# A hybrid block on 8 cores: single-pick last batches, an ending by halves, and another order of the weight loads

## The edit

It does five things. The query weights of heads 0 to 2 are queued right behind the output weights, ahead of mods 13 and 14; the last mod (15) is queued behind the sub-keys; heads 3 and 4 come behind it, heads 5 to 7 last. Mods 0 and 1 are queued one tile or two earlier. VectorE does mods 9 to 13 one place earlier each, so that two, not three, stand behind the first gate rows. In the pick loop, `weights` of a batch stands behind the product and the routing step of the batch's last pick, instead of behind the first product of the next batch; picks 126 and 127 are batches of one. The end works on each half of the columns: the square of the first half starts when TensorE has finished the first bank, the product with the row is made ahead of the inverse deviation, and one instruction for each half scales and adds.

```diff
--- before.py
+++ after.py
@@ -378,6 +378,7 @@
         weight_done = sem("weight_done")
         diag_done = sem("diag_done")
         f_mm = sem("f_mm")
+        f_half = sem("f_half")
         f_ssq = sem("f_ssq")
         f_ms = sem("f_ms")
         f_std = sem("f_std")
@@ -450,7 +451,15 @@
         MODB = 8
 
         BATCH = 2
-        BATCHES = NPICK // BATCH
+        BATCHES = NPICK // BATCH + 1
+
+        def picks(b):
+
+            if b >= BATCHES - 2:
+                return range(NPICK - BATCHES + b, NPICK - BATCHES + b + 1)
+            return range(b * BATCH, (b + 1) * BATCH)
+
+        last_picks = {picks(b)[-1]: b for b in range(BATCHES)}
         PER_HEAD = TOPK // BATCH
 
         block = ctx.enter_context(nc.Block())
@@ -494,10 +503,15 @@
                 load_tile(i)
             sp.wait_ge(ones_set, 1)
             sp.dma_start(macc[0:1].rearrange("p a n -> p (a n)"), io["b_rows"]).then_inc(brow_in, 16)
-            for m in range(ADAS):
-                for i in range(6 + 2 * m, 8 + 2 * m):
+            for m in range(2):
+                load_mod(m)
+                load_tile(6 + m)
+            for m in range(2, ADAS):
+                for i in range(4 + 2 * m, 6 + 2 * m):
                     load_tile(i)
                 load_mod(m)
+            for i in range(12, 14):
+                load_tile(i)
 
             for i in range(14, 18):
                 load_tile(i)
@@ -517,16 +531,24 @@
             for k in range(0, KD, 2):
                 sp.dma_start(w_out[:, k:k + 2], io["w_out"][k * P:(k + 2) * P, :].rearrange("(k p) n -> p k n", p=P))\
                   .then_inc(wout_in[k // 2], 16)
-            for m in range(EARLY + ADAS, NADA):
+
+            def load_wq(h):
+                sp.dma_start(wq[h], io["wq_t"][h]).then_inc(wq_in[h], 16)
+
+            for h in range(3):
+                load_wq(h)
+            for m in range(EARLY + ADAS, NADA - 1):
                 load_mod(m)
-            sp.dma_start(wq[0], io["wq_t"][0]).then_inc(wq_in[0], 16)
 
             sp.wait_ge(biased, HEADS)
             sp.dma_start(keys_sb, io["keys_t"]).then_inc(keys_in, 16)
-            for h in range(1, PH):
-                if h == 4:
-                    sp.wait_ge(out_mm, HEADS)
-                sp.dma_start(wq[h], io["wq_t"][h]).then_inc(wq_in[h], 16)
+            load_mod(NADA - 1)
+            load_wq(3)
+            load_wq(4)
+
+            sp.wait_ge(out_mm, HEADS)
+            for h in range(5, PH):
+                load_wq(h)
             for half in range(NH):
                 sp.wait_ge(out_done, half + 1)
                 cols = slice(half * HALF, (half + 1) * HALF)
@@ -775,8 +797,7 @@
                                      start=True, stop=True).then_inc(s_mm, 1)
 
             def add_rows(b):
-                for i in range(BATCH):
-                    n = b * BATCH + i
+                for n in picks(b):
                     pe.wait_ge(diag_done, n + 1)
                     pe.wait_ge(uv_in[n % PAIR_BUFS], 16 * (n // PAIR_BUFS + 1))
                     if n == 0:
@@ -786,6 +807,8 @@
                         last = nc.tensor.matmul(bank(F_BANKS + h), diag[n % DIAGS],
                                                 uv_buf[n % PAIR_BUFS][:, D + h * HALF:D + (h + 1) * HALF], start=(n == 0),
                                                 stop=(n == NPICK - 1))
+                        if n == NPICK - 1 and h == 0:
+                            last.then_inc(f_half, 1)
                     last.then_inc(f_mm, 1)
 
 
@@ -980,15 +1003,15 @@
 
             def diagonals(b):
                 act.wait_ge(weight_done, b + 1)
-                for n in range(b * BATCH, (b + 1) * BATCH):
+                for n in picks(b):
                     if n >= DIAGS:
                         act.wait_ge(f_mm, n - DIAGS + 1)
                     nc.scalar.activation(diag[n % DIAGS], ident[:], ACT.Copy,
                                          scale=weight[:, n:n + 1]).then_inc(diag_done, 1)
 
             def gelus(b):
-                cols = slice(b * BATCH, (b + 1) * BATCH)
-                act.wait_ge(dot_done, (b + 1) * BATCH)
+                cols = slice(picks(b)[0], picks(b)[-1] + 1)
+                act.wait_ge(dot_done, picks(b)[-1] + 1)
                 nc.scalar.activation(gelu[:, cols], dots[:, cols], ACT.Gelu_apprx_tanh).then_inc(gelu_done, 1)
 
             copy_queries(0)
@@ -1014,10 +1037,14 @@
                 gelus(b)
             diagonals(BATCHES - 1)
             nc.scalar.activation(spare[:, 2:3], eps[:], ACT.Sqrt)
+            act.wait_ge(f_half, 1)
+            nc.scalar.activation(prod[:, 0:HALF], bank(F_BANKS), ACT.Square, accum_out=ssq[:, TT + 2:TT + 3]).then_inc(f_ssq, 1)
             act.wait_ge(f_mm, NPICK)
-            nc.scalar.activation(prod, banks(F_BANKS), ACT.Square, accum_out=ssq[:, TT + 2:TT + 3]).then_inc(f_ssq, 1)
+            nc.scalar.activation(prod[:, HALF:], bank(F_BANKS + 1), ACT.Square, accum_out=y_rest[:, 0:1]).then_inc(f_ssq, 1)
+            act.wait_ge(f_ssq, 2)
             act.wait_ge(f_ms, 1)
-            nc.scalar.activation(std[:, TT + 2:TT + 3], std[:, TT + 2:TT + 3], ACT.Sqrt).then_inc(f_std, 1)
+            nc.scalar.activation(std[:, TT + 2:TT + 3], y_rest[:, 0:1], ACT.Sqrt, bias=y_rest[:, 1:2],
+                                 scale=1.0 / D).then_inc(f_std, 1)
 
 
         @block.gpsimd
@@ -1211,6 +1238,8 @@
             for g in range(1, PAIRS + 1):
                 if g < PAIRS:
                     biased_scores(2 * g)
+                if g == 1:
+                    add_mod(EARLY)
                 copy_probs(2 * g - 2)
                 if g < PAIRS:
                     biased_scores(2 * g + 1)
@@ -1219,24 +1248,16 @@
                 if g < PAIRS:
                     normalise(2 * g + 1)
                 if g >= 2:
-                    add_mod(EARLY + g - 2)
-            add_mod(EARLY + PAIRS - 1)
+                    add_mod(EARLY + g - 1)
+            add_mod(EARLY + PAIRS)
             for m in range(2):
                 gate_row(m)
-            for m in range(EARLY + PAIRS, NADA):
+            for m in range(EARLY + PAIRS + 1, NADA):
                 add_mod(m)
 
 
             def row(which):
                 return macc[:, which, :]
-
-            def inverse(at_, waited, ms, done):
-
-                v.wait_ge(waited, 1)
-                nc.vector.tensor_scalar(std[:, at_:at_ + 1], ssq[:, at_:at_ + 1], 1.0 / D, EPS, ALU.mult,
-                                        ALU.add).then_inc(ms, 1)
-                v.wait_ge(done, 1)
-                c.then_wait(v, nc.vector.reciprocal(rstd[:, at_:at_ + 1], std[:, at_:at_ + 1]))
 
             v.wait_ge(gate_read, NH)
             v.wait_ge(y_mm, 1)
@@ -1442,20 +1463,27 @@
             for n in range(NPICK):
                 h, i = divmod(n, TOPK)
                 product(n)
-                if n % BATCH == 0 and n >= BATCH:
-                    weights(n // BATCH - 1)
                 if h + 2 < PH:
                     route_step(h + 2, i)
                 elif n == TOPK * (PH - 2) + 2:
                     gates(PH - 1)
-            weights(BATCHES - 1)
-
-            inverse(TT + 2, f_ssq, f_ms, f_std)
-            c.then_wait(v, nc.vector.scalar_tensor_tensor(work, banks(F_BANKS), rstd[:, TT + 2:TT + 3], row(3), ALU.mult,
-                                                          ALU.mult))
-            for h in range(NH):
-                cols = slice(h * HALF, (h + 1) * HALF)
-                nc.vector.tensor_tensor(x_own[:, cols], x_own[:, cols], work[:, cols], ALU.add).then_inc(out_done, 1)
+                if n in last_picks:
+                    weights(last_picks[n])
+
+            for half in range(NH):
+                cols = slice(half * HALF, (half + 1) * HALF)
+                v.wait_ge(f_ssq, half + 1)
+                if half == 0:
+                    nc.vector.tensor_scalar(y_rest[:, 1:2], ssq[:, TT + 2:TT + 3], 1.0 / D, EPS, ALU.mult,
+                                            ALU.add).then_inc(f_ms, 1)
+                c.up(nc.vector.tensor_tensor(work[:, cols], bank(F_BANKS + half), row(3)[:, cols], ALU.mult))
+            v.wait_ge(f_std, 1)
+            c.up(nc.vector.reciprocal(rstd[:, TT + 2:TT + 3], std[:, TT + 2:TT + 3]))
+            v.wait_ge(dve, c.n)
+            for half in range(NH):
+                cols = slice(half * HALF, (half + 1) * HALF)
+                nc.vector.scalar_tensor_tensor(x_own[:, cols], work[:, cols], rstd[:, TT + 2:TT + 3], x_own[:, cols],
+                                               ALU.mult, ALU.add).then_inc(out_done, 1)
 
 
 def slab_rows(core):
```

## What the kernel has to compute

```python
h = rms_norm(x, g_pre_mix) * (1 + sc1) + sh1           # sh, sc, gt: six rows of silu(c) @ w_ada + b_ada
x = x + gt1 * rms_norm(concat([conv, attention]) @ w_out, g_post_mix)
h = rms_norm(x, g_pre_ffn) * (1 + sc2) + sh2
# peer_ffn, for each token:
qh = h @ w_q                                            # 8 heads x 2 halves x 128
s = einsum("nhpd,hpkd->nhpk", qh, sub_keys)             # 2 x 128 scores a head
idx, top_s = top 16 of the sums of the two halves' top 16
g = softmax(top_s)
act = gelu(einsum("nd,nhkd->nhk", h, u_emb[idx]))
f = einsum("nhk,nhkd->nd", g * act, v_emb[idx])         # 8 x 16 = 128 picks
return x + gt2 * rms_norm(f, g_post_ffn)
```

## Where the time went without the edit

| what | value |
|---|---|
| median of 3 runs | 636.41 us (636.33 to 638.86) |
| the profiled execution's own time | 635.52 us |
| span of the slowest core in the profile | 633.7 us (cores 628.2 to 633.7 us) |
| busy: PE / DVE / ACT / POOL | 466.1 / 371.8 / 169.5 / 124.9 us |
| HBM read | 191.55 MB, of which the gathers 134.23 MB |
| first gather issued | 215.74 us |
| last store issued, span end | 630.43 us and after, 633.7 us |

### Its profile

The page is one execution under the profiler, slowest core; times in us unless marked ns, Lnnn a source line. Parts: engine busy times, 40 slices in busy tenths (PEclk is TensorE's granted clock), DMA queues, the critical chain, the costliest instruction groups (busy, mean ns, idle before and its releaser), DMA issues.

```text
span 633.7 us, 5895 instructions; the slowest of 8 cores (628.2 to 633.7 us)
## 1 busy us (share of the span) xinstructions
PE 466.1 (74%) x1838; PEld 231.1 (36%) x1844; DVE 371.8 (59%) x989; ACT 169.5 (27%) x399; POOL 124.9 (20%) x139
## 2 busy tenths in 40 slices
PE   2468899998998656686767778768767667676774
PEld 0027655553554632242333334324322222222221
DVE  0059899986887865655545655555555554343443
ACT  1168542234524211311311311221131131111112
POOL 2000000000000332223322322233232323233200
PEclk9997999999999879898999988789888898889788
DMA  8993988496969899999999999999999999999991
GB/s 234 341 312 103 311 287 231 158 293 235 337 221 315 319 302 337 345 338 337 328 336 344 339 342 340 322 344 335 342 337 343 335 341 338 330 344 336 340 337 39
DMA packets 30433, 192.46 MB, mean 304 GB/s; under 512 B 3329, under 2 KB 3585, under 8 KB 9793
## 3 DMA queue, kind: packets, MB, share of 16 engines
q0 software_dynamic: 18432, 134.23, 62.5%
q1 hardware_dynamic: 11970, 57.86, 27.8%
HBM read 191.55 MB, written 0.52 MB: 303 GB/s over the span
## 4 chain that ended last, share of the span: by engine, by line
DMA 58%; DVE 17%; PE 13%; issue 6%; ACT 2%; SPq 2%; POOL 1%; DVEq 0%
DMA wide_reg<-in_peer_uv,idx 23%; DMA ada_reg<-in_peer_uv,idx 19%; DMA macc<-in_peer_uv,idx 9%; PE ps L786 8%; DMA wide_reg<-in_w_in_t 5%; DVE conv_reg L1138 5%; DVE macc L1124 4%; PE ps L577 2%; DMA ada_reg<-in_w_ada 2%; DVE wide_reg L1065 2%; DVE wide_reg L1087 1%; PE ps L673 1%; ACT conv_reg L986 1%; SPq L469 1%; SPq L477 1%
## 5 line engine op out<-in xcount | busy, mean ns | idle before, releaser
L1435 DVE CUSTOM_DVE_ANT_0 wide_reg<-wide_reg,ps 128x1024 f32<-128x1024 f32 x63 | 76.9, 1221 | 94.9 <-DMA wide_reg<-in_peer_uv,idx 94.9
L1041 POOL DMA_INDIRECT ada_reg<-in_peer_uv,idx x52 | 48.9, 941 | 320.7 <-DVE idx L1375 210.8
L1435 DVE CUSTOM_DVE_ANT_0 wide_reg<-ada_reg,ps 128x1024 f32<-128x1024 f32 x52 | 63.5, 1221 | 76.8 <-DMA ada_reg<-in_peer_uv,idx 76.8
L786 PE MATMUL ps<-wide_reg 128*128 128x512 f32 x132 | 67.2, 653 | 19.0 <-ACT wide_reg L986 19.0
L786 PE MATMUL ps<-ada_reg,conv_reg 128*128 128x512 f32 x112 | 58.7, 673 | 29.8 <-ACT conv_reg L986 29.8
L1041 POOL DMA_INDIRECT wide_reg<-in_peer_uv,idx x63 | 59.4, 944 | 104.8 <-PE ps L786 103.3
L786 PE MATMUL ps<-wide_reg,conv_reg 128*128 128x512 f32 x120 | 60.7, 649 | 18.7 <-ACT conv_reg L986 18.7
L786 PE MATMUL ps<-ada_reg,wide_reg 128*128 128x512 f32 x96 | 50.9, 678 | 21.4 <-ACT wide_reg L986 21.4
L577 PE MATMUL ps<-wide_reg 128*128 128x158 bf16 (+2 forms) x480 | 57.1, 282 | 6.1 <-DVE wide_reg L1087 4.2
L992 ACT ACTIVATE conv_reg<-conv_reg 128x2 f32<-128x2 f32 x64 | 13.0, 203 | 144.4 <-DVE conv_reg L1435 144.4
L786 PEld LDWEIGHTS ps<-wide_reg 128*128 128x128 f32 x132 | 27.0, 211 | 60.1 <-issue 31.2
(11 more groups left out here) (186 smaller groups left out, 547.5 us busy)
## 6 DMA issues: line engine op xcount, KB each, us to landing
ada_reg<-in_w_ada SPq DMA_DIRECT2D x20, 1024.0 KB, 8.8
wide_reg<-in_w_in_t SPq DMA_DIRECT2D x20, 512.0 KB, 6.7
wide_reg<-in_w_out SPq DMA_DIRECT2D x4, 1024.0 KB, 13.6
qkv_reg<-in_wq_t SPq DMA_DIRECT2D x4, 1024.0 KB, 25.4
slab_reg<-in_xs SPq DMA_DIRECT2D x6, 512.0 KB, 22.6
qkv_reg<-in_w_ada SPq DMA_DIRECT2D x3, 1024.0 KB, 21.9
slab_reg<-in_wq_t SPq DMA_DIRECT2D x3, 1024.0 KB, 17.1
slab_reg<-in_bias SPq DMA_DIRECT2D x5, 288.0 KB, 7.4
```

The costliest lines, as they stand in the source:

```text
L786: last = nc.tensor.matmul(bank(F_BANKS + h), diag[n % DIAGS], uv_buf[n % PAIR_BUFS][:, D + h * HALF:D + (h + 1) * HALF], start=(n == 0), s ...
L1041: pool.indirect_dma_start(uv_buf[n % PAIR_BUFS], None, io["peer_uv"], bass.IndirectOffsetOnAxis(ap=idx[:, n:n + 1], axis=0)).then_inc(uv_i ...
L1435: nc.vector.tensor_tensor_reduce(prod, uv_buf[n % PAIR_BUFS][:, 0:D], banks(Y_BANKS), 1.0, 0.0, ALU.mult, ALU.add, dots[:, n:n + 1]).then_ ...
```

## Forecast, written ahead of the run

It took the pick loop to be bound by the gathers, with DMA engines busy 0.99 of the time. 636.4 - 3.7 (end) - 1.5 (loop) + 4.0 (late last mod) = 635.2 us, range 630.5 to 639.5.

## Timing with the edit

The edit hardly moved the run time (+0.37%).

The changed kernel takes 638.92 us in the median, beside 636.41 us before. The ratio of the two is 1.0037, with a 95% interval of 1.0025 to 1.0049: slower by 0.4%, some 2.4 us. Some executions of every kernel take about 3% longer at a lower granted clock on one die (654.09 us here, at 0.81 to 0.82); ratios and intervals leave them out, medians don't. The profiled execution took 637.87 us; its slowest core is core 3 with a span of 636.1 us (cores 628.6 to 636.1 us).

The account below looks back on a forecast made before the run.

Parts of the forecast that it names:

- The mechanism of the late mod: Loads behind the projection: the last mod, now behind 12 MB, lands later and moves everything behind it, the first gather too.
- Its size: Cost of the last mod's later landing, near 195.5 us at 322 to 338 GB/s: some 4 us later than now.
- The loop's gain of 1.5 us: Pick loop: sooner freed buffers fill the idle DMA share, at most 1% of 400 us, counted as 1.5 us gained.
- The end, 3.7 us: Behind the loop: TensorE finishes near 624.0 instead of 626.6 us, halves save about one more microsecond, 3.7 us in all.
- The early mods 0 and 1: Loads of mods 0 and 1, queued earlier: counted as nothing.

## Afterwards

### Why the prediction was wrong

**The main cause of the outcome.** The kernel is 2.4 us slower because the last slices of w_ada land late ("mods" 13 and 15 of 0 to 15, each a load of 1 MB and its addition). VectorE adds all 16 slices, in program order, ahead of its first work on the output projection's result. The change queued 3 MB of query weights ahead of mods 13 to 15, and 1 MB of sub-keys ahead of mod 15. The stretch from the load of g_rows, the first in the queue behind the projection, to the first use of the output projection's result grew from 38.0 to 43.8 us, in the mean of the cores. With only those 3 MB moved back behind mod 15, and everything else of the change kept, the stretch was 37.0 us and the kernel took 632.46 us beside 637.57 before. With the new order of loads as the only change the kernel took 642.77 us, and with the old order under the rest of the change 632.71 us, both beside 637.57 us before on the same chip. The sooner `weights`, the single last picks and the end by halves win 3.5 us at the end, which is why the whole loses only 2.4 us.

**The mechanism of the late mod: right.** The prediction said that mod 15 would land only when 12 MB had gone through the queue, that the first gather would move by the same time, that mods 9 to 13 in earlier places wouldn't help, and that the early query weights end no wait. VectorE now waits 9.1 us for mods 13 and 15 on the slowest core where it waited for none, and the first gather is issued at 220.2 us in the mean of the cores instead of 214.1. From the first use to the first gather, where the query weights are needed, it is 22.3 us instead of 22.6. No run has the mods' new places alone, so that they don't help isn't shown by itself. One thing the prediction left out: it looked at the last mod alone. With mod 15 put ahead of the keys VectorE waits at most 0.63 us for it, and the stretch is still 41.05 us, 3.1 above before, for mod 13 behind the query weights.

**Its size: this is the term that failed.** The prediction gave the late mod 4.0 us: 12.6 million bytes from 157 us on, at 322 to 338 GB/s, so a landing near 195.5 us, 39.9 us behind the first load. The rate and the start were right: the slowest core moved 327 GB/s from 157 to 197 us. What was wrong is that mod 15 has landed when the bytes up to and with it have moved. VectorE could start on it 42.3 us behind the g_rows load (154.73 to 197.05), when 13.25 MB had moved: some 0.67 MB of what was queued behind it had moved too, which at 327 GB/s is 2.0 us. (At most 0.14 MB of it, what moved until 157 us, can be left over from loads before.) All eight cores show this, with 13.0 to 13.7 MB; the landing took 39.8 to 42.6 us, 41.6 in the mean, where 39.9 was predicted. The other tenths are rounding, as the prediction's own 198 against 193.6 is 4.4 and not 4.0. The measured cost is 5.8 us in the stretch and 6.2 us at the first gather, in the mean of the cores.

The Trainium skill, "DMA: Bandwidth & Descriptors", section "Queues, rings and completion order", says that one copy is split over up to 16 rings, each consumed in its own order, and that completion is not first in, first out per issuing engine. By that, a load may still miss a piece while later ones move on other rings. The trace agrees: the semaphore of a load is raised 16 times, and for mod 15 on the slowest core the first of these comes at 194.74 us, the ninth at 195.60, near the predicted 195.5, and the last at 196.96. By 195.60 some 12.8 MB had moved, close to the 12.58 that the sum counts. Over the cores the 16 are spread over 1.2 to 4.1 us, 2.1 in the mean.

With mod 15 put ahead of the keys, 1 MB fewer in front of it and issued at the same time, it landed 2.9 us sooner, about what 1 MB takes at 327 GB/s (3.2); the stretch fell by 2.8 us and the kernel took 637.96 us beside 637.57 before.

Bytes alone don't give the cost. The last mod has 4 MB more ahead of it than in the kernel before, 12.8 us at 327 GB/s, but it lands only 8.2 us later (41.45 instead of 33.24 us behind the g_rows load). Before, it was issued only at 27.5 us, when a buffer came free, with little ahead of it. And 2.5 of the 8.2 us cost nothing, as it had lain ready from 33.2 to its use at 35.7 us.

**The loop's gain of 1.5 us: this step failed too.** The prediction called the pick loop bound by the gathers, yet it took the 1% in which the DMA engines weren't busy as something that sooner freed buffers could fill. With each batch's `weights` step put behind its own last pick and nothing else changed, the loop from first gather to last product took 404.1 us beside 403.6 before, and the median gather landed 23.6 us behind its issue instead of 22.0 on the slowest cores, at 338 GB/s in both. The sooner gathers only queued longer. In the changed kernel the loop is 402.6 us, 0.9 us less than before; six kernels with parts of the change have 402.9 to 404.4 us, with no sign that the new loop is the shorter one, so this isn't clear of the scatter. Nor did the loop start faster for finding an empty queue (12 GB/s from 210 to 220 us on the slowest core): with the new order of loads alone it took 403.6 us.

**The end, 3.7 us: right.** The prediction gave 2.6 us to TensorE finishing sooner, by the sooner `weights` and the single last picks, and 1.1 us to the halves. Measured as the mean of the cores it went from 13.3 to 9.8 us, 3.5 us less. On the slowest cores TensorE's last matmul ends 4.1 us behind the start of the last product (626.48 to 630.61) instead of 6.5 (620.12 to 626.59), and the first store is issued 2.3 us behind that instead of 3.8. So the profile has 2.3 and 1.5 us. With the halves as the only change the end was 0.9 us shorter.

**The early mods 0 and 1, counted as nothing.** By the diff mod 0 is queued two tiles earlier, mod 1 three, and mods 2 and 3 two. The g_rows load is issued at 154.1 us in the mean of the cores instead of 153.5; other kernels with the old order there had 153.4 to 155.6 us, so the traces show no effect.

**The sum.** The forecast was 636.4 - 3.7 - 1.5 + 4.0 = 635.2 us. With the measured 6.2 for the late mod and nothing for the loop it would have been 636.4 - 3.7 + 6.2 = 638.9 us, which is what was measured. Two errors of 2.2 and 1.5 us, both towards the faster side, made a forecast gain of 1.2 us of a loss of 2.4. That the mended sum fits to a tenth is partly chance: the 6.2 us contain 0.6 us by which the g_rows load was issued later, and the loop's 0.9 us are left out. The mean spans of the two profiled executions differ by 1.7 us.

### What to carry to other kernels

Before a load is moved ahead in a shared queue, list for each load behind it how many bytes now stand in front and which engine's program order waits for it first; a load that isn't needed yet and overtakes one that is costs its transfer time less the slack that the other had (2.5 us here). Look at every load behind it, not at the last alone: mod 13 was late too. Price a landing at the bytes ahead of it, its own, and some more (0.67 MB here) of what is queued behind. In the pick loop, which moved bytes at its full rate, sooner freed buffers only lengthened each transfer's time in the queue.

Compare one stretch over all cores: here it had the same length to 0.02 us on eight cores whenever instructions set it, and a spread of microseconds whenever transfers did, which tells at once which kind of term a change has added.

### What the runs showed of the hardware

The stretch from the g_rows load to the projection's first use took 37.96 to 37.98 us on all eight cores while no load ended it, and 42.09 to 44.88 us once one did. Cores that came to their queue of weights sooner were served faster. From the issue of g_rows to the landing of mod 15, cores 1, 5 and 7, which began at 152.1 to 152.6 us, moved 331 to 333 GB/s; cores 0, 3, 4 and 6, which began at 154.2 to 156.4 us, 308 to 313 GB/s; core 2, which began at 154.4 us, 322 GB/s. Much of the difference lies in the first 5 us, 263 to 279 against 161 to 184 GB/s; behind them it is 339 to 343 against 328 to 331. The runs don't show the cause.

The 16 completions of one load didn't come together: on the slowest core of the changed kernel the first and the last came 1.6 to 2.8 us apart for each of the 18 loads (0.5 or 1 MB) issued from 154 us on, most of them while the engines were 0.99 busy.

From 260 to 600 us, in the pick loop, each core of the changed kernel moved 337 to 339 GB/s.

The Trainium skill, "HBM Reference", section "Specifications (TRN2)", puts the share of one core at about 358 GB/s while both cores of a pair stream. The loop's 338 GB/s, with the DMA engines 0.99 busy, lies a little under it; no run here shows what holds it there.
